# Quarter-wise first shift and scale, matching input-projection chunks, single-row biases, and reversed queries in a decoder block

**Trace summary.** How to read it: one execution, slowest core, us unless ns; L and a number is a source line. 1 busy time by engine, 2 the same in 40 slices (tenths; PEclk the granted TensorE clock), 3 DMA queues, 4 the chain that set the end, 5 groups by cost and what they waited for, 6 DMA issues and landing times.

```text
span 1251.4 us, 16035 instructions
## 1 busy us (share of the span) xinstructions
PE 1161.3 (93%) x6019; PEld 536.2 (43%) x6019; DVE 435.1 (35%) x822; ACT 213.4 (17%) x343; POOL 20.8 (2%) x41
## 2 busy tenths in 40 slices
PE   3999999998999998989898989999999989999996
PEld 1777889995333333323232333333333323223232
DVE  3327765674323322222223232323322222323223
ACT  4245644442000100000000000000100000000001
POOL 0000110001000000000000000000000000000000
PEclk8899999998999999999998999999999999999999
DMA  9987756588999999999999999999999999999995
GB/s 331 370 307 278 244 206 203 202 338 315 384 417 418 417 418 418 418 418 418 418 418 418 418 418 418 391 419 418 417 418 418 418 417 418 418 418 418 418 417 214
DMA packets 101798, 471.38 MB, mean 377 GB/s; under 512 B 8921, under 2 KB 10282, under 8 KB 66954
## 3 DMA queue, kind: packets, MB, share of 16 engines
q1 hardware_dynamic: 98696, 468.31, 93.4%
q10 hardware_dynamic: 3074, 2.68, 0.7%
HBM read 469.89 MB, written 1.06 MB: 376 GB/s over the span
## 4 chain that ended last, share of the span: by engine, by line
PE 56%; DMA 26%; SPq 13%; DVE 2%; ACT 2%; issue 2%; DVEq 0%; POOL 0%; POOLq 0%; ACTq 0%
DMA expert<-in_w_gate_up 23%; PE ps L909 16%; PE ps L698 15%; PE ps L945 11%; SPq L424 8%; PE ps L881 4%; SPq L428 4%; PE ps L854 3%; DMA stage<-in_w_in 1%; PE ps L836 1%; PE ps L614 1%; SPq L445 1%; PE ps L929 1%; ACT r_work L1149 1%; DMA ada_first<-in_w_ada 1%
## 5 line engine op out<-in xcount | busy, mean ns | idle before, releaser
L909 PE MATMUL ps<-expert,r_work 128*64 128x512 f32 x2048 | 465.4, 605 | 44.2 <-DMA expert<-in_w_gate_up 43.4
L909 PEld LDWEIGHTS ps<-expert,r_work 128*64 128x64 f32 x2048 | 143.2, 139 | 351.9 <-issue 260.6
L945 PE MATMUL ps<-expert,r_work 128*64 128x512 f32 x1024 | 226.8, 595 | 11.5 <-ACT r_work L1149 11.5
L1575 DVE TENSOR_SCALAR r_v<-ps 128x512 f32<-128x512 f32 x32 | 22.1, 692 | 457.5 <-PE ps L909 457.5
L1145 ACT ACTIVATE r_v<-r_v 128x512 f32<-128x512 f32 x32 | 20.2, 630 | 741.6 <-DVE r_v L1575 741.6
L945 PEld LDWEIGHTS ps<-expert,r_work 128*64 128x64 f32 x1024 | 77.6, 137 | 140.1 <-issue 131.8
L698 PE MATMUL ps<-x_hi,w_hi 128*128 128x256 f32 x352 | 103.0, 293 | 8.7 <-DVE x_lo L1242 8.7
L1248 DVE TENSOR_TENSOR w_lo<-stage,w_hi 128x2048 fp32r<-128x2048 f32 x36 | 82.4, 2290 | 72.4 <-ACT w_hi L1007 72.4
L698 PE MATMUL ps<-x_lo,w_hi 128*128 128x256 f32 x352 | 101.0, 287 | 0.0
L698 PE MATMUL ps<-x_hi,w_lo 128*128 128x256 f32 x352 | 100.9, 287 | 0.0
L1595 DVE TENSOR_TENSOR r_work<-ps,r_gb 64x512 f32<-64x512 f32 x64 | 44.1, 688 | 150.5 <-PE ps L945 150.0
(11 more groups left out here) (209 smaller groups left out, 848.7 us busy)
## 6 DMA issues: line engine op xcount, KB each, us to landing
expert<-in_w_gate_up SPq DMA_DIRECT2D x256, 1024.0 KB, 20.5
expert<-in_w_down SPq DMA_DIRECT2D x128, 1024.0 KB, 21.5
stage<-in_w_in SPq DMA_DIRECT2D x26, 1024.0 KB, 5.5
stage<-in_w_ada SPq DMA_DIRECT2D x16, 1024.0 KB, 7.0
ada_first<-in_w_ada SPq DMA_DIRECT2D x16, 512.0 KB, 12.2
stage<-in_w_o_attn SPq DMA_DIRECT2D x4, 1024.0 KB, 5.7
stage<-in_w_merge SPq DMA_DIRECT2D x4, 1024.0 KB, 5.3
stage<-in_w_out_conv SPq DMA_DIRECT2D x2, 1024.0 KB, 5.3
```

Of the source, the lines that this page charges most:

```text
L909: mm = pe.matmul(ps[CAP * g:CAP * g + CAP, j, :], xg[:, 2 * (k % 4) + k // 4, :], buf[:, col:col + 512], start=False, stop=(k == KD - 1))
L945: mm = pe.matmul(ps[CAP * half:CAP * half + CAP, 6, :], aT[:, ch, CAP * g:CAP * g + CAP], expert[n][:, 1024 * (q % 2) + 512 * half:1024 * ...
```

**Old kernel.**

| what | value |
|---|---|
| median of three runs | 1251.48 us (1251.11 to 1257.21) |
| profiled execution, its own time | 1253.27 us |
| span of that execution | 1251.4 us |
| TensorE busy | 1161.3 us (93%) |
| VectorE busy | 435.1 us (35%) |
| ScalarE busy | 213.4 us (17%) |
| DMA | 471.38 MB, mean 377 GB/s |

**Reference program.**

```python
mod = jnp.dot(jax.nn.silu(c), w_ada[l]) + b_ada[l]              # 1024 -> 6 x 1024
sh1, sc1, g1, sh2, sc2, g2 = jnp.split(mod[:, None, :], 6, axis=-1)
h = rmsnorm(x, norm1_g[l]) * (1.0 + sc1) + sh1
proj = jnp.einsum('bsd,de->bse', h, w_in)                        # 1024 -> 6656 columns
# q, k: 8 heads x 2 x 64, v: 8 heads x 128
logits = einsum(q_blk, k) * scale + bias[rel]                    # bias from a table of 32 buckets x 8 heads
logits = where(rel >= 0, logits, min)
attn = softmax(logits[0]) - lam * softmax(logits[1])             # differential attention
o = attn @ v                                                     # then rmsnorm, W_o_attn, conv branch, merge
x = x + g1 * merged @ w_merge
x = x + g2 * MoE(rmsnorm(x) * (1 + sc2) + sh2)                   # 32 experts, top 4, 402.7 MB of weights
out = rmsnorm(x, normf_g)
```

**Modification.**

- The first half of the first shift and scale is split in two quarters of d (256 columns of shift and 256 of scale each, pieces of 1 KB instead of 2 KB); the second half stays whole. Order of the transfers: quarter 0 (2 MB), chunk 0, quarter 1 (2 MB), chunk 1, chunk 2, second half (4 MB), chunk 3.
- Chunks 0 and 1 hold, instead of four row blocks of Q0 and of K0, two row blocks of both, so that chunk 0 needs quarter 0 of h alone and chunk 1 quarter 1.
- For chunks 0, 1 and 3 the three passes run one after the other over the whole chunk, so that high by high starts before the low parts exist; the transposes of x stand between the two pieces of quarter 0.
- `b_ada` is read as a single row per group onto cleared tiles, not as 32 equal rows; the transfers of its rest and of the router weights are issued later, inside the chunk loop.
- Queries are stored in reverse order (when q is evacuated), so the bias rows read back from DRAM fit without the flip; that removes four flip matmuls on TensorE and four evacuations on ScalarE. The attention output is put in order again when it is evacuated. The bias is read back after the split of chunk 4 instead of before that of chunk 1.

```diff
+def backward(ap, blocks):
+    dims = [list(ap.ap[0])]
+    if blocks > T:
+        dims.append([T * P, blocks // T])
+    return bass.AP(tensor=ap.tensor, offset=ap.offset + P - 1, ap=dims + [[P, T], [-1, P]])
...
+            def ada_quarter(q):
+                for c in range(2):
+                    n = 2 * q + c
+                    for j in range(4):
+                        row = P * (4 * c + j)
+                        src = w_ada[0, row:row + P, 0:SLOT].rearrange("p (g q n) -> p g q n", g=2, q=4)[:, :, q, :]
+                        dst = ada_first[n][:, 512 * j:512 * j + 512].rearrange("p (g n) -> p g n", g=2)
+                        sp.dma_start(dst, src).then_inc(first_landed[n], 16)
...
-            ada_half(0)
+            ada_quarter(0)
             for n, what in enumerate(STREAM):
+                if what == ("w", 1):
+                    ada_quarter(1)
...
                 if what == ("w", 3):
-                    ada_half(1)
+                    ada_half()
...
-            for c in range(4):
-                ada_first_chunk(0, c)
-            pe.wait_ge(mod_ready, 1)
-            pe.wait_ge(lam_ready, 2)
-            mod_turn(0)
+            ada_quarter_chunk(0, 0)
+            turn_x()
+            ada_quarter_chunk(0, 1)
+            pe.wait_ge(vec_ready, 1)
+            pe.wait_ge(mod_ready, 1)
+            mod_turn(0)
+            def product_pass(n, step):
+                if step == 0:
+                    pe.wait_ge(h_hi_ready, (1, 2, 2, 4)[n])
+                    pe.wait_ge(hi_ready, n + 1)
...
+                elif step == 1:
+                    pe.wait_ge(h_lo_ready, min(n, 2) + 1)
+                else:
+                    pe.wait_ge(lo_ready, n + 1)
+                w_part = (w_hi, w_hi, w_lo)[step][n % 2]
+                x_part = (x_hi, x_lo, x_hi)[step]
...
-                if n in (1, 2):
-                    ada_first_chunk(1, 2 * n - 2)
-                    ada_first_chunk(1, 2 * n - 1)
-                product(n)
-                if n == FLIP_AFTER:
...
-                    for b in range(4):
-                        pe.matmul(ps[:, 2 + b, :], flip, hankel[:, 2 * b:2 * b + 2, :], start=True,
-                                  stop=True).then_inc(flip_done, 1)
+                if n == 2:
+                    bias_rows()
+                    lam_column()
+                    for c in range(3):
+                        ada_half_chunk(c)
+                if n == 0:
+                    product_pass(0, 0)
+                    ada_quarter_chunk(1, 0)
+                    ada_quarter_chunk(1, 1)
+                    product_pass(0, 1)
+                    pe.wait_ge(mod_ready, 2)
+                    pe.wait_ge(modT_ready, 1)
+                    mod_turn(1)
+                    product_pass(0, 2)
+                elif n in (1, 3):
+                    for step in range(3):
+                        product_pass(n, step)
+                else:
+                    product(n)
...
-                    ins = act.activation(qT[:, first:first + 2, :], pair, ACT.Copy, scale=HD ** -0.5)
+                    ins = act.activation(qT[:, first:first + 2, :].rearrange("p b (t n) -> p b t n", t=T),
+                                         backward(src, 2 * T), ACT.Copy, scale=HD ** -0.5)
...
-                    act.activation(o_hi[:, n - 3, :], ps[:, 7, 0:S], ACT.Copy, scale=sub[:, 0:1]).then_inc(oT_hi, 1)
+                    act.activation(o_hi[:, n - 3, :].rearrange("p (t n) -> p t n", t=T), backward(ps[:, 7, 0:S], T),
+                                   ACT.Copy, scale=sub[:, 0:1]).then_inc(oT_hi, 1)
...
-            act.dma_start(hankel, dap(scratch, 0, [[1, P], [384, H], [1, S]])).then_inc(bias_back, 16)
...
-                act.dma_start(bada[32 * g:32 * g + 32, 2:4, :],
-                              dap(b_ada, SLOT + 512 * g, [[0, 32], [SLOT, 2], [1, 512]])).then_inc(ada_rest_landed, 16)
+                if n == 3:
+                    for g in range(4):
+                        act.dma_start(bada[32 * g:32 * g + 1, 2:4, :],
+                                      dap(b_ada, SLOT + 512 * g,
+                                          [[0, 1], [SLOT, 2], [1, 512]])).then_inc(ada_rest_landed, 16)
...
+                if n == BIAS_AFTER:
+                    act.wait_ge(bias_out, 16)
+                    act.wait_ge(ada_used, 5)
+                    act.dma_start(bias_t, dap(scratch, 0, [[1, P], [384, H], [1, S]])).then_inc(bias_back, 16)
```

More of the change, by code:

```diff
@@ L63 @@
 NVEC = 41
+K_OF = [slice(0, 2), slice(2, 4), slice(4, 8)]
 M_SH1, M_SC1, M_SH2, M_SC2 = 0, 8, 24, 32
-C_ID, C_TRI, C_ONE, C_IOTA, C_THR, C_PAIR, C_FLIP, C_QUAD = 0, 128, 256, 384, 448, 452, 454, 582
-NCONST = 454
-NDRAM = 582 + 32
+C_ID, C_TRI, C_ONE, C_IOTA, C_THR, C_PAIR, C_FOUR, C_QUAD = 0, 128, 256, 384, 448, 452, 454, 455
+NCONST = 455
+NDRAM = 455 + 32
 NSMALL = 1300
@@ L228, in block_kernel @@
         bada = r_bada[:, :].rearrange("p (b n) -> p b n", b=4)
-        mod = [bada[:, b, :] for b in range(4)]
+        mod_q = [r_work[:, 512 * q:512 * q + 512] for q in range(2)]
+        mod = [*mod_q, *(bada[:, b, :] for b in range(1, 4))]
         bT = r_conv[:, 0:1024].rearrange("p (k n) -> p k n", k=KC)
@@ L401, in block_kernel, with front_source @@
         out_dram = out[0].rearrange("(t p) n -> t p n", p=P)
-        def front_source(what):
+        def front_source(what, half=0):
             if what[0] == "ada":
@@ L407, in front_source @@
             p, j = CHUNKS[what[1]]
+            if what[1] < 2:
+                first = win[:, 2 * what[1] + half, PANEL_COL[Q0]:PANEL_COL[Q0] + 512]
+                return dap(first, 0, [list(first.ap[0]), [PANEL_COL[K0] - PANEL_COL[Q0], 2], [1, 512]])
             if p in PANEL_COL:
@@ L431, in _, with ada_half @@
                 sp.dma_start(x_sb[:, t, :], x_dram[t]).then_inc(x_landed, 16)
-            sp.dma_start(cst[:, :], consts[:, 0:C_FLIP]).then_inc(rows_landed, 16)
-            def ada_half(half):
+            sp.dma_start(cst[:, :], consts[:, 0:NCONST]).then_inc(rows_landed, 16)
+            def ada_quarter(q):
[7 more added lines that the diff above has]
+                    if n == 0:
+                        sp.wait_ge(bada_cleared, 2)
+                        for qq in range(2):
+                            sp.dma_start(mod_q[qq][0:1, :].rearrange("p (g n) -> p g n", g=2),
+                                         dap(b_ada, 256 * qq, [[0, 1], [1024, 2], [1, 256]])).then_inc(ada_b_landed, 16)
+                    if n == 1:
+                        for i, v in enumerate((lambda_q1, lambda_k1, lambda_q2, lambda_k2)):
+                            sp.dma_start(lam_rows[:, i, :], v).then_inc(lam_landed, 16)
+            def ada_half():
                 for c in range(4):
-                    n = 4 * half + c
+                    n = 4 + c
                     if n >= 5:
@@ L442, in ada_half @@
                         row = P * (2 * c + j)
-                        src = w_ada[0, row:row + P, 0:SLOT].rearrange("p (g h n) -> p g h n", g=2, h=2)[:, :, half, :]
+                        src = w_ada[0, row:row + P, 0:SLOT].rearrange("p (g h n) -> p g h n", g=2, h=2)[:, :, 1, :]
                         dst = ada_first[n][:, 1024 * j:1024 * j + 1024].rearrange("p (g n) -> p g n", g=2)
                         sp.dma_start(dst, src).then_inc(first_landed[n], 16)
[L446 to L456, removed]
+                    if n == 4:
                         for g in range(2):
-                            sp.dma_start(bada[32 * g:32 * g + 32, 0:2, :],
-                                         dap(b_ada, 1024 * g, [[0, 32], [512, 2], [1, 512]])).then_inc(ada_b_landed, 16)
-            ada_half(0)
+                            sp.dma_start(bada[32 * g:32 * g + 1, 1, :],
+                                         dap(b_ada, 1024 * g + 512, [[0, 1], [1, 512]])).then_inc(ada_h_landed, 16)
+            ada_quarter(0)
             for n, what in enumerate(STREAM):
+                if what == ("w", 1):
+                    ada_quarter(1)
+                    sp.dma_start(table, rel_bias_table).then_inc(bias_in, 16)
+                    sp.dma_start(hot, buckets).then_inc(bias_in, 16)
                 if what == ("w", 3):
-                    ada_half(1)
+                    ada_half()
                 buf, landed, _ = front_chunk(n)
@@ L474, in _ @@
                 elif early == 1:
[L475 to L476 removed]
+                    sp.wait_ge(h_hi_ready, 4)
+                    sp.wait_ge(h_lo_ready, 3)
                 elif early == 2:
@@ L591, in _, with turn_x, bias_rows, lam_column @@
             pe.transpose(ps[:, 7, 0:NVEC], rows, ident[0:NVEC, 0:NVEC]).then_inc(vec_turned, 1)
[L593 to L605, removed]
+            def turn_x():
+                for t in range(T):
+                    pe.wait_ge(xn_ready, t + 1)
+                    for k in range(KD):
+                        m = pe.transpose(ps[:, 2 + k // 2, (k % 2) * S + t * P:(k % 2) * S + t * P + P],
```

(123 more changed lines are left out.)

132 lines of the change are left out of this document (64 added, 68 removed).

**Estimate beforehand.** It took DMA as the limit of the first 57.6 us, with the full-DMA expert loop moving forward unchanged in length. Sum: 1251.5 - 11 - 3.4 + 1.4, about 1238.5 us, 8 times in 10 between 1233 and 1245 us.

**After the run.** New time over old: 0.990, so faster.

The changed kernel took 1240.36 us (median of 4 runs, 1239.29 to 1241.70), against 1251.76 us for the kernel before with one more run beside it. The ratio of the two is 0.990, 95% interval 0.9871 to 0.9929. In a later set of runs the two took 1241.34 and 1253.26 us, ratio 0.9908 (0.9893 to 0.9923). The spans of the two profiled executions are 1251.4 us and 1238.0 us. So the change is worth 11.4 to 11.9 us in the times and 13.4 us in the one pair of spans.

The account below looks back on a forecast made before the run.

Parts of the forecast that it names:

- DMA is the limit: First 57.6 us, where the change acts: transfers bound the stretch, and the chain waits until 49.6 us for chunk 3.
- chunk 3's landing sets the start of its product: Front half: chunk 3 lands earlier and its product follows 2 to 3 us later, near 46.5 us, 11 us earlier.
- there in time: Ahead of chunk 3's product: TensorE is ready when the chunk lands, as it begins near 17 us instead of 30.7.
- the 44 forecast: Transfer queue, front half: chunk 3 of w_in should land near 44 us instead of 49.6.
- the 5.5 us of the bytes: First 57.6 us: about 1.9 MB of transfers leave the stretch, 5.5 us at 346 GB/s.
- 3.44 us of flip matmuls: On the chain: the flip matmuls vanish, counted as a gain of 3.4 us in the sum.
- quarter 0 and chunk 0 let it begin near 17 us: Start of TensorE's work: these 3 MB let it begin near 17 us instead of 30.7.
- The charge of 1.4 us: Set against the gains: about 1.4 us for reversed PSUM reads, 1 KB pieces of w_ada and a lower clock.
- a gain too large for chunk 3: Front half: the continuous TensorE stretch from chunk 3's product starts near 46.5 us, 11 us earlier.

**Why the prediction was right, and where it was not.**

**The outcome.** Forecast were 1238.5 us and a gain of 13 us; measured were 1240.4 us, a gain of 11.4 us (11.9 in a later set of runs), and 13.4 us between the spans of the two profiled executions. The direction and the size held.

**The main cause.** TensorE begins its first product with h at 19.46 us instead of 30.72 us, since that product now needs a quarter of the first shift and scale instead of half, and only high parts (the low part of chunk 0 was there at 23.0 us). Then it has no wait at all up to 250 us. So the product of chunk 3, behind which it had no wait before either, starts at 48.33 us instead of 57.62. That is 9.3 us: 11.3 from the earlier first product and 2.0 from the wait ahead of chunk 3 that is gone, less 4.0, because 4.9 us of other TensorE work (the `w_ada` matmuls and transposes of quarter 1, the bias and lambda matmuls) now stand behind the first product instead of ahead of it, while the products of chunks 0 and 1 take 1.0 us less. Another 1.56 us come from the clock in that product: before, it followed an idle stretch of 2.0 us and the granted clock from 57.6 to 61.4 us was 0.59, between the two levels of 1.2 and 2.4 GHz; after, it follows work, the clock is 1.00, and the same 48 matmuls take 5.94 us instead of 7.50. The flip matmuls that are gone give 3.44 us. The expert loop, with DMA full at 408 GB/s in both kernels, keeps its length (944.6 and 945.3 us) and moves forward whole, since its loads are released from the front half.

**The step that failed: "DMA is the limit" of the first 57.6 us, and chunk 3's landing sets the start of its product.** The prediction took the landing of chunk 3 (49.61 us before), moved it 5.5 us forward for 1.9 MB less, and put the product 2 to 3 us behind it, with TensorE "there in time". The runs show otherwise. Chunk 3 landed at 42.15 us, earlier than the 44 forecast, and its product started 6.2 us later, not 2 to 3, with TensorE working without a rest ahead of it (its first product at 19.46 us, not near 17). With the same bytes and the same landing but the three passes interleaved again, the product started at 56.06 us. With only the bytes moved and all else as before, it started at 54.79 us, 9.4 us after a split that was not waiting for DMA, behind TensorE work unbroken since 28.94 us; had the landing set it, it would have started near 52 us. (The time of that kernel, 5.0 us below the kernel before with an interval of 3.4 to 7.6, does not decide between the two.) The trace of the kernel before could have told it: TensorE was busy from 30.72 to 55.6 us and idle only 2.0 us ahead of chunk 3. The landing did end last there, but a wait of 17 us for a transfer in the chain was 2 us for the engine that mattered, since it had other work.

**The size of the landing's shift.** It was 7.5 us and not the 5.5 us of the bytes, as the 32 equal rows of `b_ada` cost more than their bytes. From 12 to 16 us the kernel before moved 263 GB/s; with single rows there and no other transfer changed before 20 us it moved 386. As an estimate, the missing 0.5 MB at 386 GB/s are 1.3 us, for 0.26 MB of such rows. This also moved TensorE's start in the kernel with only the bytes moved: chunk 0 was split at 21.49 us instead of 23.81, and the first product began at 28.94 us instead of 30.72. The rest of `b_ada` stood in the queue later in the same form; how much of the shift is its is not shown.

**Bytes do matter, elsewhere.** With the early bytes put back into the changed kernel it took 1248.1 us (the kernel before beside it 1253.6) and the expert loop began 8.1 us later (6.8 against a second profile of the changed kernel). TensorE then waited 3.9 us for the second half of `w_ada`, which stands in the queue ahead of chunk 3. The two causes lean on each other. At the start of the expert loop, the late bytes alone gave 3.6 us, and in the changed kernel putting them back cost 8.1 us. With the bytes back, the earlier start of TensorE kept 6.0 of the 14.1 us at that place: it is worth less unless the queue keeps up, and a shorter queue is worth less unless TensorE can start.

**What each part is worth.** The reversed queries: 3.44 us of flip matmuls in the trace, as forecast; alone they took the kernel from 1253.6 to 1248.4 us, a gain of 5.1 us with an interval of 3.5 to 7.8, so the 3.44 us rest on the trace and not on the times. The passes one after the other: with them undone the changed kernel took 1249.0 us on a chip where the kernel before took 1253.6, and its expert loop began 9.2 us later (7.9 against the second profile), about 1 us of it because the `w_ada` matmuls of quarter 1 were moved ahead of the first product as well. The quarters: with two halves and everything else of the change it took 1243.8 us against 1241.3, and the loop began 3.6 us later than in the changed kernel beside it (4.9 against its first profile). The prediction tied the early start to the quarters ("quarter 0 and chunk 0 let it begin near 17 us") and named the passes only for chunk 3. The runs put the passes first: with quarters and without them the loop started at 301.93 us, with passes and without quarters at 297.62 us. The parts overlap, so these figures do not add up to the whole.

**The charge of 1.4 us** for reversed reads, 1 KB pieces and a lower clock was wrong in sign where the clock is concerned, empty for the reversed reads, and right in sign for the pieces. The reversed evictions took 599, 458 and 483 ns against 597, 456 and 482. The clock cost less than before, as TensorE no longer pauses between chunks 2 and 3, and the products of chunks 0 and 1 took 1.0 us less as well. That the sum came out right is in part luck: a gain too large for chunk 3 (11 us against 9.3), worked out from the wrong limit, met a clock that gave 1.6 us where a cost was charged. The Trainium skill ("TensorE: Matmul & The Clock Gate", "Wait — 56ns, not 53.3ns?") has back-to-back matmuls of N columns start N / 1.2 GHz apart at the low level, and N / 2.4 GHz and some 2.5 ns apart at the high one; for 256 columns that gives, as an estimate, 213 and 109 ns. In the first product of the kernel before they started 0.21 us apart at a granted clock of 0.50 and 0.12 us apart at 1.00, so the low level agrees and the high one is about 10 ns slower here.

**The 1 KB pieces of w_ada** did slow the queue while they ran: 348 GB/s from 16 to 20 us of the changed kernel, when all its packets were under 2 KB, against 388 in the same stretch of the kernel before. For the 4 MB of both quarters that is, as an estimate, 1.2 us of the queue. No run isolates what it cost in time. The transfers that left the stretch gave more, as the queue moved 360 GB/s in the first 48.3 us of the changed kernel against 346 in the first 57.6 us before, and from the first product on TensorE waited for no transfer. The Trainium skill ("DMA: Bandwidth & Descriptors", "Specifications") sets the least transfer for the full rate at 512 bytes. This trace does not agree, as 1 KB pieces are above that and were 10% slower than larger ones.

**Times and spans.** The medians moved by 11.4 us and the spans by 13.4. The profiled execution of the kernel before took 1253.27 us, 1.5 us above its median of 1251.76, while that of the changed kernel took 1240.28, at its median. The other 0.4 us lie outside the span, from the first to the last record: 1.9 us before, 2.3 us changed. The kernels with reversed queries have 2.1 to 2.4 us there, the others 1.8 to 1.9; why is open.

**What stays open.** Two profiles of the changed kernel differ by 1.3 us at the start of the expert loop, so the worth of each part is known to no better than that.

**What to carry to other kernels.**

A long DMA wait in the chain says when the data came, not when the engine behind it was free: before moving a landing, add up that engine's own work from its start and its idle time just ahead of the wait. When operands are split into a high and a low part, run the product that needs only high parts first; here that order was worth more (7 to 8 us) than halving the first transfer once more (3.6 to 4.9 us). And an earlier start of the compute and a shorter transfer queue should be tried together, since each alone hits the other's limit. Before pricing a transfer by its bytes, read the rate of the stretch in which it runs.

**What the runs showed of the hardware that was not expected.**

- Equal rows cost more than their bytes: while 32 equal rows of `b_ada` (0.26 MB) were read, the queue moved 263 GB/s from 12 to 16 us in the kernel before, and 386 GB/s with single rows in their place, with the DMA engines equally busy (1.05).
- The granted clock read 1.00 from 9.8 to 16 us in the changed kernel, and yet the same 8 matmuls of `w_ada` took 1.94 us at 9.85 us and 1.07 us at 14.80 us, after 3 us of transposes. Near the start of a launch the figure did not tell how fast TensorE ran.
- The same program had different clocks in two profiles: the first 16 matmuls took 2.56 us in one and 3.78 us in the other, and the expert loop began at 292.72 and 294.03 us. A difference of 1.3 us at that place between two kernels is within what one kernel does.
- Short waits can cost more behind them than in them: with the bytes put back, TensorE was busy for 2.64 of 6.00 us, with waits of 2.21 and 1.19 us, and the granted clock then fell to 0.50 (1.2 GHz). The next 12 matmuls of 128x512 took 4.18 us, against 2.99 us in the changed kernel.
